# A two-layer hybrid decoder on eight cores: stage A of the next chunk issued during the end of the current one

## The chip, the cores and the metric

The kernel runs on the 8 cores of one Trainium2 chip. Each core takes one of the 8 batch elements and does all of its work alone; the cores exchange nothing. The metric is the device time of the slowest core in microseconds (us). A core has a matrix engine (TensorE, PE in the profile), a vector engine (VectorE, DVE), a scalar engine for activations (ScalarE, ACT), a general one (GpSimd, POOL) and SyncE (SP), which issues transfers. Each engine works through its own queue in order, and semaphores tie the queues together.

## The reference

For one batch element, 16 learned tokens are put ahead of 2048 inputs of 1024 channels, and two layers follow. What matters here is layer 0:

```python
def swa_conv_mixer(h, pos, w_in, sinks, conv_w, conv_b, ln_g, ln_b, w_pw2, w_out):
    q, k, v, g_a, glu_in, g_b = _split(h @ w_in, AB_SPLITS)
    q = apply_rope(q.reshape(b, l, SWA_HEADS, HEAD_DIM), pos)
    k = apply_rope(k.reshape(b, l, SWA_KV_HEADS, HEAD_DIM), pos)
    a = sliding_window_sink_attention(q, k, v, sinks).reshape(b, l, SWA_WIDTH) * jax.nn.silu(g_a)
    u = glu_in[..., :CONV_CHANNELS] * jax.nn.sigmoid(glu_in[..., CONV_CHANNELS:])
    c = jax.nn.silu(layer_norm(causal_depthwise_conv(u, conv_w, conv_b), ln_g, ln_b))
    c = (c @ w_pw2) * jax.nn.silu(g_b)
    return jnp.concatenate([a, c], axis=-1) @ w_out
# layer 0: h = h + rms_norm(swa_conv_mixer(rms_norm(h, pre), ...), post)
# layer 1: the same frame around stick-breaking attention (not touched here)
```

Attention looks at the block of 128 positions itself, the block before it and the block with the learned tokens; the convolution has 31 taps for each of 512 channels.

## The kernel before, in words

All operands stay in SBUF. The padded sequence is 17 blocks of 128 positions. Layer 0 goes through it in chunks of two blocks (256 positions): 9 chunks, the last with one block, so there are 8 places where one chunk follows another. A small recording layer (`Sched`) writes each engine's queue in the order of the Python code and adds a wait for every dependence; nothing is reordered. That is why all instructions of the profile have the line of the helper, L78.

One chunk (`l0_chunk`) has these stages, in the order of the code:

- **Stage A.** Five rope jobs (four for the queries, one for the key): 16 matmuls of 256 columns into one PSUM bank, two VectorE multiplications with cos and sin into `ropeA` and `ropeB`, a GpSimd addition of the two. `ropeA` and `ropeB` exist once, so that the next job's multiplications wait for the addition. Then two gate jobs (16 matmuls, two Silu on ScalarE) and one value job for each block (8 matmuls of 128 columns, one Copy on ScalarE). The cos and sin table of the chunk comes by a transfer into `cs`.
- **Attention.** Four rounds (two blocks, two groups of heads). A round multiplies keys with queries into banks 4, 5 and 6, takes Exp on ScalarE, runs one or two "side" jobs (the projections of the convolution's input and its gate) on TensorE, and multiplies with the values into bank 7.
- **Convolution.** Four groups of 128 channels. VectorE builds diagonal matrices of the taps (eight builds of up to four taps in a group, two buffers), TensorE multiplies them with the input; ScalarE copies the result, its bf16 form and its square; two "statistics" matmuls go into banks 4 and 5. During groups 1 and 2 the two blocks of the next chunk are normalised and transposed into `xnT`.
- **Layer norm** of the 512 channels (ScalarE mean, VectorE variance, ScalarE Ln and Exp, VectorE eight products, ScalarE four Silu), then **pw2**, a 512 by 512 projection (16 matmuls, four VectorE multiplications).
- **Output projection**: 16 matmuls of 512 columns for each block, and the **epilogue** of each block: two Square on ScalarE, Ln and Exp, then two VectorE multiplications (`STT`) into the single buffer `ptmp`, each followed by a GpSimd addition to the residual.

PSUM has 8 banks. Projections and convolution share three in turn, and the output projection takes four of the others:

```python
b_ = [1, 2, 3][pbi[0] % 3]          # next_bank: projections, convolution, pw2
bk = 4 + ti                         # attention: keys times queries, tiles 0 to 2
obanks = [(5, 6), (4, 7)]           # output projection: block 0, block 1
```

## Time and profile before

| what | value |
|---|---|
| time, median of 2 runs | 2406.92 us (2406.51 to 2407.33) |
| time of the profiled execution | 2407.64 us |
| span of its slowest core, from the first to the last instruction | 2406.1 us |
| spans of the eight cores | 2394.3 to 2406.1 us |
| TensorE busy | 1793.5 us, 75% |
| ScalarE busy | 1427.9 us, 59% |
| VectorE busy | 935.3 us, 39% |
| GpSimd busy | 169.8 us, 7% |

The profile is of one execution, on core 5, the slowest. Times in it count from the first instruction of that core. Layer 0 takes the first thousand microseconds or so, of which about the first hundred are mostly the loading of weights; the rest is layer 1. A share of busy time is a mean over both layers. "Granted clock" is the clock that the chip gives TensorE: 1.00 is 2.4 GHz, 0.50 is 1.2 GHz.

### The profile page before, as it was taken

To read this page: it belongs to the slowest core of one execution; us is meant where nothing else is said; L and a number is where in the kernel's file an instruction comes from. 1 tells how busy PE (TensorE), PEld (TensorE's weight loads), DVE (VectorE), ACT (ScalarE), POOL (GpSimd) and SP (SyncE) were. 2 spreads that over 40 slices of the span, in tenths; PEclk is the share of its full clock that TensorE was granted. 3 is DMA by queue.
4 is the path that set the end of the run, shared out by engine and by line. 5 is a ranking of instruction groups with operands and counts; after the bars stand their busy time and mean duration, and the time that the engine had idled before them with its cause. 6 is when DMAs were issued, how large, how long until landed. Compare 5 with 4: busy or idle time off the path is not lost.

```text
span 2406.1 us, 37267 instructions; the slowest of 8 cores (2394.3 to 2406.1 us)
## 1 busy us (share of the span) xinstructions
PE 1793.5 (75%) x10913; PEld 924.7 (38%) x10913; DVE 935.3 (39%) x1843; ACT 1427.9 (59%) x3025; POOL 169.8 (7%) x248
## 2 busy tenths in 40 slices
PE   0468586766767586629879888798887988879886
PEld 0335253444535253426334343343433434333222
DVE  0142524343342524453443434434344343443332
ACT  0125242434424242343988979889698797987962
POOL 2001010010101011010000000000000000000014
PEclk9778787887878797658999999999899999998998
DMA  9600000000000000011001010010100101002002
GB/s 184 148 1 5 1 5 1 5 6 1 5 0 5 1 3 1 1 30 19 1 1 18 1 19 1 1 18 1 19 1 1 19 1 19 1 1 36 1 36 105
DMA packets 21537, 43.59 MB, mean 18 GB/s; under 512 B 2384, under 2 KB 13776, under 8 KB 21344
## 3 DMA queue, kind: packets, MB, share of 16 engines
q0 software_dynamic: 13680, 21.01, 5.9%
q1 hardware_dynamic: 7664, 20.20, 2.6%
q8 instruction: 97, 1.59, 0.3%
q14 instruction: 96, 0.79, 0.1%
HBM read 53.82 MB, written 8.39 MB: 26 GB/s over the span
## 4 chain that ended last, share of the span: by engine, by line
PE 48%; ACT 24%; issue 12%; DVE 8%; SPq 3%; POOL 2%; DMA 1%; ACTq 1%; DVEq 0%; POOLq 0%
PE ps L78 48%; ACT arena L78 24%; DVE arena L78 8%; SPq L93 3%; POOL arena L78 2%; DMA arena<-rope 1%; ACT L78 1%; ACTq L63 1%; DVEq L63 0%; POOLq L112 0%; POOLq L63 0%; SPq L63 0%
## 5 line engine op out<-in xcount | busy, mean ns | idle before, releaser
L78 PE MATMUL ps<-arena 128*128 128x256 bf16 (+7 forms) x10913 | 1793.5, 311 | 596.1 <-DVE arena L78 282.3
L78 PEld LDWEIGHTS ps<-arena 128*128 128x128 bf16 (+2 forms) x10913 | 924.7, 103 | 1464.4 <-issue 1266.0
L78 ACT ACTIVATE arena<-ps 128x512 f32<-128x512 f32 (+5 forms) x1768 | 812.4, 528 | 233.6 <-PE ps L78 211.7
L78 DVE TENSOR_TENSOR arena<-arena 128x512 bf16<-128x512 f32 (+8 forms) x1106 | 624.6, 600 | 436.8 <-ACT arena L78 233.1
L78 ACT ACTIVATE arena<-arena 128x512 bf16<-128x512 f32 (+6 forms) x999 | 480.0, 532 | 101.2 <-DVE arena L78 74.3
L78 ACT ACT_TABLE_LOAD x122 | 156.5, 1283 | 323.7 <-PE ps L78 308.2
L78 DVE TENSOR_TENSOR arena<-ps,arena 128x256 bf16<-128x256 f32 (+7 forms) x322 | 155.2, 498 | 412.6 <-PE ps L78 277.8
L78 ACT ACTIVATE arena<-ps,arena 128x256 f32<-128x256 f32 (+1 forms) x36 | 16.7, 465 | 306.4 <-PE ps L78 306.4
L78 DVE CAST arena<-ps 128x128 bf16<-128x128 f32 (+1 forms) x208 | 69.2, 333 | 272.0 <-PE ps L78 271.1
L78 POOL TENSOR_TENSOR arena<-arena 128x512 f32<-128x512 f32 (+2 forms) x111 | 108.5, 980 | 472.7 <-DVE arena L78 351.6
L93 POOL DMA_DIRECT2D arena<-w x72 | 38.5, 547 | 963.0 <-PE ps L78 961.5
L78 DVE SCALAR_TENSOR_TENSOR arena<-ps,arena 128x512 f32<-128x512 f32 x66 | 49.6, 752 | 99.4 <-POOL arena L78 67.8
L78 DVE TENSOR_SCALAR arena<-ps 128x256 bf16<-128x256 f32 (+1 forms) x72 | 29.5, 410 | 150.7 <-PE ps L78 150.6
L78 DVE TENSOR_SCALAR arena<-arena 128x1024 bf16<-128x1024 f32 x34 | 25.6, 753 | 84.8 <-ACT arena L78 84.8
L78 POOL COPY arena<-arena 128x30 bf16<-128x30 bf16 x36 | 9.7, 268 | 615.9 <-PE ps L78 615.9
L93 POOL DMA_DIRECT2D arena<-wout x16 | 8.9, 576 | 173.1 <-PE ps L78 148.4
L78 ACT ACTIVATION_READ_ACCUMULATOR arena<-ps 128x1 f32 x66 | 12.9, 196 | 0.0
L78 DVE RECIPROCAL arena<-arena 128x4 f32<-128x4 f32 x34 | 6.1, 178 | 3.5
L78 ACT ACTIVATION_READ_ACCUMULATOR arena<-arena 128x1 f32 x34 | 6.4, 188 | 0.0
L93 POOL DMA_DIRECT2D arena<-wpw x4 | 2.2, 621 | 0.0
L93 POOL DMA_DIRECT2D arena<-cst x3 | 1.8, 599 | 3.0 <-issue 2.1
L78 DVE MEMSET arena<- 128x1024 f32 x1 | 0.9, 912 | 1.4 <-PEq L183 1.4
(5 smaller groups left out, 0.8 us busy)
## 6 DMA issues: line engine op xcount, KB each, us to landing
arena<-x SPq DMA_DIRECT2D x16, 512.0 KB, 48.6
arena<-w POOLq DMA_DIRECT2D x64, 128.0 KB, 5.0
out<-arena SPq DMA_DIRECT2D x16, 512.0 KB, 2.6
arena<-w POOLq DMA_DIRECT2D x8, 864.0 KB, 38.7
arena<-wout POOLq DMA_DIRECT2D x16, 256.0 KB, 37.6
arena<-rope SPq DMA_DIRECT2D x8, 256.0 KB, 3.1
arena<-rows SPq DMA_DIRECT2D x2, 512.0 KB, 20.9
arena<-cst POOLq DMA_DIRECT2D x1, 512.0 KB, 8.8
```

What stands on the lines that cost most here:

```text
L63: self.q[eng].append(lambda e, h=h, v=v: e.wait_ge(h, v))
L78: self.q[eng].append(lambda e, name=name, kw=kw, h=h: getattr(e, name)(**kw).then_inc(h, 1))
L93: self.q[eng].append(lambda e, kw=kw, h=h: e.dma_start(**kw).then_inc(h, 16))
```

## The change

Stage A is cut into a list of jobs (`stage_a_jobs`) in its old order: the table's transfer, rope 0 to rope 4, the two gate jobs, the value jobs. For the first chunk the list is run through before the loop. From then on the rest of the chunk (`l0_rest`: attention to epilogue) issues the jobs of the next chunk between its own instructions: the transfer after the second block's norm, rope 0 after the statistics matmuls of convolution group 2, rope 1 after those of group 3, ropes 2 and 3 after Ln and Exp of the layer norm, rope 4 and gate job 0 after its Silu, gate job 1 after the first block's output projection, value job 0 after the second's, value job 1 at once behind it, and then the epilogues. The jobs themselves, their buffers and their banks are as before. The diff also takes out unused early returns (`STG`), which are left out here.

```diff
-            def l0_chunk(b0, nb, nxt=None):
-                t0 = b0 * 128
+            def mk_proj(nb):
                 nt = nb * 128
...
+            def stage_a_jobs(b0, nb):
...
+                def job_rope(i):
+                    def run():
+                        bk = next_bank()
+                        oc_a, oc_b = (C_Q + i, C_QS + i) if i < 4 else (C_K, C_KS)
+                        proj(bk, 0, oc_a)
+                        proj(bk, 256, oc_b)
+                        TT('dve', ropeA[:, 0:nt], bank(bk)[:, 0:nt], cs[:, 0, 0:nt], ALU.mult, [('ps', bk), 'cs'], ['ropeA'])
...
+                jobs.append(job_cs)
                 for i in range(5):
...
+                    jobs.append(job_rope(i))
                 for i in range(0, 4, 2):
...
+                    jobs.append(job_ga(i))
                 for bi in range(nb):
...
+                    jobs.append(job_v(bi))
+                return jobs
+
+            def l0_rest(b0, nb, nxt):
...
+                def pop_next(k):
+                    for _ in range(k):
+                        if nxt_jobs:
+                            nxt_jobs.pop(0)()
...
+                        if i - 1 == nxt[1] - 1:
+                            nxt_jobs.extend(stage_a_jobs(nxt[0], nxt[1]))
+                            pop_next(1)
...
                     MM(bank(5)[:, 0:nt], ones512, ysq[:, i, 0:nt], i == 0, i == 3, [('ysq', i), 'cst'], [('ps', 5)])
+                    if i >= 2:
+                        pop_next(1)
...
                 ACT(rstdc[:, 0:nt], var_sb[:, 0:nt], AF.Exp, ['var'], ['var'], scale=-0.5)
+                pop_next(2)
                 for i in range(4):
                     TT('dve', zt[:, i, 0:nt], acc[:, i, 0:nt], mean_sb[:, 0:nt], ALU.subtract, [('acc', i), 'mean'], [('acc', i)])
...
+                pop_next(2)
                 for oc in range(4):
...
                     outproj_mm((lambda c, bi=bi: mixT[:, c, bi * 128:(bi + 1) * 128]),
                                [('mixT', bi)] + [('mixTc', oc) for oc in range(4)], wout0, 'wout0', obanks[bi])
+                    pop_next(1)
+                pop_next(99)
                 for bi in range(nb):
                     outproj_epi(b0 + bi, junk, ptmp, obanks[bi], sc=8 + 8 * bi)

             l0_norm(0, 2)
+            for job in stage_a_jobs(0, 2):
+                job()
             for b0 in range(0, NB, 2):
                 nb0 = b0 + 2
-                l0_chunk(b0, min(2, NB - b0), (nb0, min(2, NB - nb0)) if nb0 < NB else None)
+                l0_rest(b0, min(2, NB - b0), (nb0, min(2, NB - nb0)) if nb0 < NB else None)
```

In the listings of queue order that follow, `arena` is SBUF, `ps` is PSUM, and a row is an instruction of its engine, with its output and input, the shape of the output and how often it stands in a row.

VectorE before, from the diagonal builds of convolution group 3 (128x512 and 128x384) through the variance and the eight products of the layer norm (128x256 x8), pw2 (x4) and the epilogues to the next chunk's stage A, whose ten rope multiplications open the row of x12:

```order
L78 TENSOR_TENSOR arena<-arena 128x512 x7
L78 TENSOR_TENSOR arena<-arena 128x384
L78 TENSOR_TENSOR arena<-arena 128x256
L78 TENSOR_TENSOR arena<-ps,arena 128x256
L78 TENSOR_TENSOR arena<-arena 128x256 x8
L78 TENSOR_TENSOR arena<-ps,arena 128x256 x4
L78 TENSOR_TENSOR arena<-arena 128x1
L78 SCALAR_TENSOR_TENSOR arena<-ps,arena 128x512 x2
L78 TENSOR_TENSOR arena<-arena 128x1
L78 SCALAR_TENSOR_TENSOR arena<-ps,arena 128x512 x2
L78 TENSOR_TENSOR arena<-ps,arena 128x256 x12
```

VectorE now, from the pair of rope 0 on:

```order
L78 TENSOR_TENSOR arena<-ps,arena 128x256 x2
L78 TENSOR_TENSOR arena<-arena 128x512 x7
L78 TENSOR_TENSOR arena<-arena 128x384
L78 TENSOR_TENSOR arena<-ps,arena 128x256 x2
L78 TENSOR_TENSOR arena<-arena 128x256
L78 TENSOR_TENSOR arena<-ps,arena 128x256 x5
L78 TENSOR_TENSOR arena<-arena 128x256 x8
L78 TENSOR_TENSOR arena<-ps,arena 128x256 x6
L78 TENSOR_TENSOR arena<-arena 128x1
L78 SCALAR_TENSOR_TENSOR arena<-ps,arena 128x512 x2
L78 TENSOR_TENSOR arena<-arena 128x1
L78 SCALAR_TENSOR_TENSOR arena<-ps,arena 128x512 x2
```

Rope 0's pair stands ahead of the builds of group 3, rope 1's ahead of the variance, those of ropes 2 and 3 (in x5, behind the variance's second instruction) ahead of the eight products, and rope 4's ahead of the four multiplications of pw2 (x6).

ScalarE before, from Ln, Exp and the four Silu of the layer norm (x6) through the two epilogues (Square x2, Ln and Exp, twice) and stage A (Silu x4, Copy x2) to the next attention's first Exp (128x512 x3):

```order
L78 ACTIVATE arena<-arena 128x256 x6
L78 ACTIVATE arena<-ps 128x512 x2
L78 ACTIVATE arena<-arena 128x1 x2
L78 ACTIVATE arena<-ps 128x512 x2
L78 ACTIVATE arena<-arena 128x1 x2
L78 ACTIVATE arena<-ps 128x256 x4
L78 ACTIVATE arena<-ps 128x2x64 x2
L78 ACTIVATE arena<-ps 128x512 x3
```

ScalarE now, the same stretch:

```order
L78 ACTIVATE arena<-arena 128x256 x6
L78 ACTIVATE arena<-ps 128x256 x4
L78 ACTIVATE arena<-ps 128x2x64 x2
L78 ACTIVATE arena<-ps 128x512 x2
L78 ACTIVATE arena<-arena 128x1 x2
L78 ACTIVATE arena<-ps 128x512 x2
L78 ACTIVATE arena<-arena 128x1 x2
L78 ACTIVATE arena<-ps 128x512 x3
```

The gates' Silu and the values' Copy stand ahead of the epilogues' Square, not behind them.

TensorE, one piece of the difference, at the end of a chunk (lines with - are before, with + now): before, the last value job and the next attention's first matmul; now, the rest of the first block's output projection (128x512 x15), gate job 1 (128x256 x16), the second block's (128x512 x16), the value jobs (128x128 x16) and the next attention's first matmul:

```order
-L78 MATMUL ps<-arena 128x128 [waits E_act]
-L78 MATMUL ps<-arena 128x128 x7
-L78 MATMUL ps<-arena 128x512 [waits E_pool]
+L78 MATMUL ps<-arena 128x512 x15
+L78 MATMUL ps<-arena 128x256 x16
+L78 MATMUL ps<-arena 128x512 x16
+L78 MATMUL ps<-arena 128x128 x16
+L78 MATMUL ps<-arena 128x512 [waits E_pool,E_act,E_dve]
 L78 MATMUL ps<-arena 128x512 x5
```

The first matmul of attention waited for GpSimd alone; now it waits for ScalarE and VectorE too, and what stands between it and the output projection is one gate job and the value jobs.

## Rows read from the trace of the kernel before

**Rows 1.** The page's first line.

```profile
span 2406.1 us, 37267 instructions; the slowest of 8 cores (2394.3 to 2406.1 us)
```

**Rows 2.** Busy time by stretch, chunk 4 to 5; header names the columns.

```profile
core 5: us, PE busy (x) PEld busy (x) DVE busy (x) ACT busy (x) POOL busy (x), PEclk, DMA share, GB/s
...
613.60:618.40 4.80, 0.00 (x0) 0.00 (x0) 3.45 (x9) 2.94 (x6) 0.00 (x0) 0.64 0.00 0
618.40:623.70 5.30, 4.06 (x17) 2.11 (x18) 2.15 (x6) 1.52 (x3) 0.00 (x0) 0.50 0.02 5
623.70:631.50 7.80, 7.80 (x34) 3.44 (x35) 0.55 (x2) 3.56 (x9) 0.00 (x0) 0.90 0.00 0
631.50:639.00 7.50, 5.22 (x48) 4.44 (x46) 3.35 (x7) 1.19 (x5) 3.87 (x4) 0.99 0.00 1
639.00:648.90 9.90, 9.84 (x81) 8.01 (x81) 3.02 (x8) 2.68 (x7) 4.06 (x6) 0.83 0.10 28
```

**Rows 3.** Timeline of TensorE: start, us, work; in brackets idle before, releaser.

```profile
605.75 1.47 PE L78 MATMUL ps<-arena 128*128 128x256 bf16 x10 [1.23 <-ACT arena L78]
...
610.81 0.96 PE L78 MATMUL ps<-arena 128*128 128x256 bf16 x7 [0.35 <-DVE arena L78]
613.00 0.57 PE L78 MATMUL ps<-arena 128*128 128x256 bf16 x2 [1.23 <-ACT arena L78]
618.48 1.36 PE L78 MATMUL ps<-arena 128*128 128x256 bf16 x3 [4.91 <-ACT arena L78]
...
623.68 13.04 PE L78 MATMUL ps<-arena 128*128 128x512 bf16 x80 [0.68 <-DVE arena L78]
639.06 21.30 PE L78 MATMUL ps<-arena 128*128 128x256 bf16 x180 [2.33 <-DVE arena L78]
```

**Rows 4.** Timeline of VectorE over the same stretch.

```profile
604.24 1.30 DVE L78 TENSOR_TENSOR arena<-arena 128x512 bf16<-128x512 bf16 x2 [0.35 <-PE ps L78]
...
608.43 1.29 DVE L78 TENSOR_TENSOR arena<-arena 128x512 bf16<-128x512 bf16 x2 [0.25 <-PE ps L78]
609.97 1.16 DVE L78 TENSOR_TENSOR arena<-arena 128x512 bf16<-128x512 bf16 x2 [0.25 <-PE ps L78]
613.85 0.43 DVE L78 TENSOR_TENSOR arena<-arena 128x256 f32<-128x256 f32 x1 [2.72 <-ACT arena L78]
...
615.93 3.03 DVE L78 TENSOR_TENSOR arena<-arena 128x256 f32<-128x256 f32 x7 [0.79 <-ACT arena L78]
...
631.11 0.75 DVE L78 SCALAR_TENSOR_TENSOR arena<-ps,arena 128x512 f32<-128x512 f32 x1 [1.98 <-PE ps L78]
...
635.35 0.75 DVE L78 SCALAR_TENSOR_TENSOR arena<-ps,arena 128x512 f32<-128x512 f32 x1 [1.27 <-POOL arena L78]
...
641.99 0.76 DVE L78 TENSOR_TENSOR arena<-ps,arena 128x256 f32<-128x256 f32 x2 [0.97 <-POOL arena L78]
```

**Rows 5.** Timeline of ScalarE over the same stretch.

```profile
617.73 2.20 ACT L78 ACTIVATE arena<-arena 128x256 bf16<-128x256 f32 x4
...
628.18 0.60 ACT L78 ACTIVATE arena<-ps 128x512 bf16<-128x512 f32 x1 [1.09 <-PE ps L78]
...
630.91 0.58 ACT L78 ACTIVATE arena<-ps 128x512 bf16<-128x512 f32 x1
...
631.68 0.60 ACT L78 ACTIVATE arena<-ps 128x512 bf16<-128x512 f32 x1
...
647.38 1.79 ACT L78 ACTIVATE arena<-ps 128x256 bf16<-128x256 f32 x6
649.52 1.28 ACT L78 ACT_TABLE_LOAD   x1 [0.35 <-PE ps L78]
```

**Rows 6.** Timeline of GpSimd over the same stretch.

```profile
604.65 0.34 POOL L78 COPY arena<-arena 128x30 bf16<-128x30 bf16 x1 [13.41 <-PE ps L78]
611.90 0.21 POOL L78 COPY arena<-arena 128x30 bf16<-128x30 bf16 x1 [6.91 <-PE ps L78]
...
641.17 0.72 POOL L78 TENSOR_TENSOR arena<-arena 128x256 bf16<-128x256 f32 x1 [1.00 <-DVE arena L78]
```

More of the change, by code:

```diff
@@ L406, in l0_chunk @@
-                if STG <= 2:
-                    return
-                for i in range(0, 4, 2):
-                    bk = next_bank()
-                    proj(bk, 0, C_GA + i)
-                    proj(bk, 256, C_GA + i + 1)
-                    for u in range(2):
-                        ACT(gaT[:, i + u, 0:nt], bank(bk)[:, u * 256:u * 256 + nt], AF.Silu, [('ps', bk)], [('gaT', i + u)])
-                for bi in range(nb):
-                    bk = next_bank()
-                    for kc in range(8):
-                        MM(bank(bk)[:, 0:128], xnT[:, kc, bi * 128:(bi + 1) * 128], w0[:, kc, C_V * 128:(C_V + 1) * 128],
-                           kc == 0, kc == 7, xkeys + w0keys, [('ps', bk)])
-                    ACT(vext[:, b0 + bi, :, 0:64], bank(bk)[:, 0:128].rearrange('p (g d) -> p g d', g=2), AF.Copy,
-                        [('ps', bk)], [('v', b0 + bi)])
@@ L421, in l0_chunk, with job_cs, job_ga, run @@
-                if STG <= 3:
-                    return
+                return proj, xkeys
+            def stage_a_jobs(b0, nb):
+                t0 = b0 * 128
+                nt = nb * 128
+                proj, xkeys = mk_proj(nb)
+                jobs = []
+                def job_cs():
+                    DMA('sp', 'cs', cs[:, :, 0:nt], rope3[:, :, t0:t0 + nt], writes=['cs'])
+                def job_rope(i):
[5 more added lines that the diff above has]
+                        TT('dve', ropeA[:, 0:nt], bank(bk)[:, 0:nt], cs[:, 0, 0:nt], ALU.mult, [('ps', bk), 'cs'], ['ropeA'])
+                        TT('dve', ropeB[:, 0:nt], bank(bk)[:, 256:256 + nt], cs[:, 1, 0:nt], ALU.mult, [('ps', bk), 'cs'],
+                           ['ropeB'])
+                        if i < 4:
+                            TT('pool', qT[:, i, 0:nt], ropeA[:, 0:nt], ropeB[:, 0:nt], ALU.add, ['ropeA', 'ropeB'], [('qT', i)])
+                        else:
+                            TT('pool', kT[:, t0:t0 + nt], ropeA[:, 0:nt], ropeB[:, 0:nt], ALU.add, ['ropeA', 'ropeB'],
+                               [('kT', b0 + bi) for bi in range(nb)])
+                    return run
+                def job_ga(i):
+                    def run():
+                        bk = next_bank()
+                        proj(bk, 0, C_GA + i)
+                        proj(bk, 256, C_GA + i + 1)
+                        for u in range(2):
+                            ACT(gaT[:, i + u, 0:nt], bank(bk)[:, u * 256:u * 256 + nt], AF.Silu, [('ps', bk)], [('gaT', i + u)])
+                    return run
+                def job_v(bi):
+                    def run():
+                        bk = next_bank()
+                        for kc in range(8):
+                            MM(bank(bk)[:, 0:128], xnT[:, kc, bi * 128:(bi + 1) * 128], w0[:, kc, C_V * 128:(C_V + 1) * 128],
+                               kc == 0, kc == 7, xkeys + w0keys, [('ps', bk)])
+                        ACT(vext[:, b0 + bi, :, 0:64], bank(bk)[:, 0:128].rearrange('p (g d) -> p g d', g=2), AF.Copy,
+                            [('ps', bk)], [('v', b0 + bi)])
+                    return run
+                jobs.append(job_cs)
+                for i in range(5):
+                    jobs.append(job_rope(i))
+                for i in range(0, 4, 2):
+                    jobs.append(job_ga(i))
+                for bi in range(nb):
+                    jobs.append(job_v(bi))
+                return jobs
@@ L423, in l0_chunk @@
+            def l0_rest(b0, nb, nxt):
+                nt = nb * 128
+                proj, xkeys = mk_proj(nb)
+                nxt_jobs = []
+                def pop_next(k):
+                    for _ in range(k):
+                        if nxt_jobs:
+                            nxt_jobs.pop(0)()
                 side = []
@@ L482, in l0_chunk @@
                        [('mixT', bi)])
-                if STG <= 4:
-                    return
                 while side:
                     side.pop(0)()
-                if STG <= 5:
-                    return
                 for i in range(4):
@@ L530, in l0_chunk @@
                        [('mixTc', oc)])
-                if STG <= 7:
-                    return
                 obanks = [(5, 6), (4, 7)]
```

16 lines of the change are left out of this document (removed).

## The prediction

> **What bounds the kernel now.** I read the page first for the span [rows 1], then the busy time by stretch around one place where a chunk follows another, chunk 4 to 5 [rows 2], then each engine's timeline there [rows 3 to 6]. Layer 1 isn't touched; the change can act at the 8 places where one chunk of layer 0 follows another, and I cost one of them and multiply.
>
> In such a place no engine is full. Between convolution group 3 and pw2 TensorE does nothing for 4.91 us but wait for the layer norm on ScalarE and VectorE [rows 3], and the granted clock falls: 0.64 in that stretch, 0.50 during pw2, 0.90 in the next [rows 2]. The output projection and the first three rope jobs then run in one piece of 13.04 us and end at 636.7; there TensorE waits 2.33 us, because VectorE is still in the epilogues and no bank comes free [rows 3]. From 639.06 it works without a gap for 21.30 us: the rest of stage A, and then the first two rounds of attention. The epilogues, a chain of ScalarE, VectorE and GpSimd, run beside stage A and so cost almost nothing now. That is the cover to watch: stage A is what hides them.
>
> Two prices are needed throughout. A matmul of 256 columns at the full clock takes 5.22 / 48 = 0.109 us, by the stretch from 631.5 [rows 2], so a rope or gate job takes 16 x 0.109 = 1.74 us, and one of 512 columns 0.218. A rope job's pair on VectorE takes 0.76 us and the next one's starts 0.97 after it, one turn in 1.73, because GpSimd's addition of 0.72 lies between [rows 4, 6]. TensorE and the turn are equally fast.
>
> **The change part by part**, as the shift of the next attention's first matmul against before.
>
> *What goes.* The output projection ends 5.22 us ahead of the end of its piece, at 636.7 - 5.2 = 631.5 [rows 2, 3]. The first keys-times-queries matmuls end shortly ahead of the table load at 649.52 [rows 5]: two of 512 columns, 0.44, and some 0.2 of signalling put the start at 648.9. All of stage A that stands in this gap of 17.4 us goes.
>
> *Rope 0* stands behind the statistics of group 2. These start at 605.75 and take 0.57 (the same two at 613.00) [rows 3]; rope 0 then ends near 608.1. VectorE's pair stands ahead of group 3's builds and waits for it: until 608.9. Now the first two builds are made at 604.24, while TensorE waits for ScalarE; that cover is lost. Build pairs follow one another every 609.97 - 608.43 = 1.54 us [rows 4], as each waits for TensorE to free its buffer, so the fourth pair starts at 608.9 + 3 x 1.54 = 613.5 in place of 609.97: +3.6. Not below 1.7, the matmuls alone, nor above 4.3, if GpSimd's addition of 0.72 holds a build up.
>
> *Rope 1* stands behind the statistics of group 3 and its pair ahead of the variance: 1.74, 0.1 and 0.76 us after the statistics end at 613.57, then 0.1, where the variance now starts 0.28 after them: +2.4. *Ropes 2 and 3* stand between the variance and the products. Two turns of 1.73 after rope 1's pair, and two products' instructions of 0.43 each, make 4.35 us from that pair to the first normalised group; now that takes from 613.85 to 615.93 + 0.43, 2.5 us. GpSimd's four copies of 0.21 [rows 6] fit between two turns. So 4.35 - 0.1 - 2.5 = +1.8, together +4.2 at the first Silu. Low end 2.4, if both turns were hidden in the wait for Ln and Exp; high end 4.9, with one addition more in the way. Rope 4's matmuls and gate job 0's fall into TensorE's wait for the products, at no cost.
>
> *pw2.* The four Silu still come 0.55 apart (2.20 / 4) [rows 5]. With TensorE busy through the layer norm I take the clock as full. pw2's third output needs the bank of gate job 0, so two more Silu of 0.3 (1.79 / 6) [rows 5]. From start to output projection: 1.75 (three Silu and a signal), 0.8, two times 0.44, 0.67 for the last multiplication: 4.1 in place of 623.68 - 618.48 = 5.2: -1.1. If the clock stays at half, 0.
>
> *Output projection, gate job 1, values*: 32 x 0.218 + 1.74 + about 1.0 (16 matmuls of half the columns) = 9.7 in place of 7.8 [rows 2]: +1.9; +2.7 with the 0.8 that the half clock costs there now.
>
> *The epilogues lose their cover.* ScalarE works in order, and the values' Copy stands ahead of the first Square: 0.2 + 0.3 us after the last value matmul. Square to Square takes 631.68 - 630.91 = 0.77 and the second Square to the first STT 631.11 - 628.18 = 2.93 [rows 4, 5]. Attention's first matmul needs bank 4, which the third STT reads: 635.35 - 631.11 = 4.24 later, 0.75 long. With 0.1: 9.3 us in which TensorE has nothing, in place of the 17.4: -8.1 (ends -7.6 and -8.6, by the 0.5 of Copy and signals).
>
> *The clock behind that wait.* After the 4.91 us of idle time the clock stayed at half for the 5.3 us of the next stretch and 2 x 0.10 x 7.8 = 1.6 of the one behind it, which is 3.4 us of lost work for a full engine. After the 2.33 us it was 0.83 in 9.9 us: 3.4 us at half, 1.7 lost [rows 2]. Attention's first rounds are full [rows 3], so I take the middle, +2.5.
>
> The sum is 3.6 + 4.2 - 1.1 + 1.9 - 8.1 + 2.5 = **+3.0 us** a place, 8 x 3.0 = 24 in all. The last place, whose next chunk is one block, I count like the others. On the profiled execution's 2407.64, which is 0.7 above the median shown, that makes 2431.6; against the median **2431**. The table's transfer stands where it stood in SP's queue and waits only for the last reader of `cs`; nothing for it.
>
> *A rule against the change.* GpSimd's copy at 604.65, beside a pair of builds, took 0.34 us, the one at 611.90 with VectorE idle 0.21; the builds took 1.30 as a pair, beside 1.29 elsewhere [rows 4, 6]. So GpSimd waited and VectorE did not, and my sum has nothing for it. The Trainium skill, "SBUF — State Buffer", section "Who interferes with whom", says that a VectorE instruction with two SBUF inputs and a GpSimd instruction that reads SBUF exclude each other, and that whichever starts second waits for all of the first. By it the additions of ropes 0 and 3, which now lie beside builds and products, could each hold VectorE for 0.72: +1.4 a place, 2443 in all. The trace agrees that there is such a wait; here it shows only GpSimd as the one that waits.
>
> **The rivals.** *Ropes cost only their matmuls* (rope 0 at 1.7, ropes 1 to 3 at 2.4): -0.7 a place, 2402. For it: VectorE has idle time in both stretches. Against it: each pair stands ahead of what TensorE or ScalarE needs next.
>
> *Full clock after the epilogues' wait*: +0.5, 2411. Against it, both idle gaps in the rows cost clock.
>
> *The clock falls before the layer norm, not after it* (slower). Rope 0 and the late builds leave holes around group 3. If TensorE then has the half clock, ropes 1 to 3 take 3.48 each, and as they set the turn, the layer norm waits 3 x 1.74 = 5.2 more: 3.0 + 5.2 = +8.2 a place, 2473. It ends beyond 2% if more than 6.0 a place is lost. For it: the clock falls in this very gap now. Against it: group 3 itself leaves TensorE idle for part of each turn, and its last seven matmuls still took 0.96, a rate that only the full clock allows.
>
> *Attention does not wait for the epilogues* (faster): then 17.3 goes in place of 8.1 and 2.5 of clock isn't lost: -8.7, 2338. Only if bank 4 came free early; the queue order shows the wait.
>
> **How the numbers follow.** Forecast 0.60, cheap ropes 0.14, no clock loss 0.08, clock lost early 0.13, no epilogue wait 0.05. A change within 2%, 48 us, is about what a measurement of this kernel cannot tell from none. Faster 0.05, within 2% 0.82, slower 0.13. All high ends together make 4.3 + 4.9 + 0 + 2.7 - 7.6 + 3.4 = +7.7, 2469; the range stops at +7, **2463**, as they hardly meet, and leaves out the early clock loss. Below it takes in the cheap ropes with the epilogue's low end: -0.7 - 0.5 = -1.2, **2398**.
>
> **What would show it.** In the profile after: group 3's first build behind a 0.76 us pair; the variance about 6 us later after group 2 than now; no idle time of 4.9 us ahead of pw2; instead an idle time of TensorE of 8 to 10 us after the values, ended by VectorE, with the half clock behind it. The forecast is wrong if that wait is under 6 us, or if the clock is at half between group 3 and pw2.

## The result, and the profile after

The changed kernel took 2454.78 us (median of 11 runs), the kernel before on the same chips 2407.07 (median of 10). The ratio is 1.0181, with a 95% interval of 1.0151 to 1.0212: slower, by 0.0181 x 2407 = 43.6 us or 5.45 us for each of the 8 places where one chunk follows another. The ratios leave out executions in which a whole die was disturbed, so they differ a little from the quotient of two medians. The forecast was +24 in all, 3.0 a place. The interval reaches past 2%, so it stays open whether the change is over or under the 2% that the forecast's chances speak of.

The first line of the page after, beside that of before [rows 1]:

```profile
span 2452.9 us, 36988 instructions; the slowest of 8 cores (2430.7 to 2452.9 us)
```

Core 6 is the slowest here. TensorE's timeline on it, from the statistics of convolution group 2 in chunk 4 to the attention of chunk 5, answers to [rows 3]:

```profile
627.02 3.67 PE L78 MATMUL ps<-arena 128*128 128x256 bf16 x18 [1.23 <-ACT arena L78]
632.36 0.60 PE L78 MATMUL ps<-arena 128*128 128x256 bf16 x4 [1.68 <-DVE arena L78]
633.50 1.20 PE L78 MATMUL ps<-arena 128*128 128x256 bf16 x8 [0.54 <-DVE arena L78]
...
639.71 9.31 PE L78 MATMUL ps<-arena 128*128 128x256 bf16 x82 [1.22 <-ACT arena L78]
649.99 0.62 PE L78 MATMUL ps<-arena 128*128 128x256 bf16 x2 [0.97 <-DVE arena L78]
...
655.02 9.54 PE L78 MATMUL ps<-arena 128*128 128x512 bf16 x63 [1.06 <-DVE arena L78]
673.67 0.58 PE L78 MATMUL ps<-arena 64*128 64x512 bf16 x1 [9.10 <-DVE arena L78]
```

The row of 627.02 is the statistics of group 2 and rope 0 (2 + 16 matmuls). At 632.36 group 3 starts, late and in short pieces, as its builds come late. The row of 639.71 holds the statistics of group 3 (2 matmuls), ropes 1 to 4 (64) and gate job 0 (16): TensorE works through the layer norm, and the idle time ahead of pw2 is 0.97 us where it was 4.91. The row of 655.02 is the output projection with gate job 1 and the value jobs, and behind it the engine has nothing for 9.10 us.

VectorE over the same stretch [rows 4]:

```profile
630.86 0.76 DVE L78 TENSOR_TENSOR arena<-ps,arena 128x256 f32<-128x256 f32 x2 [5.70 <-PE ps L78]
631.53 2.42 DVE L78 TENSOR_TENSOR arena<-arena 128x512 bf16<-128x512 bf16 x3
642.21 0.76 DVE L78 TENSOR_TENSOR arena<-ps,arena 128x256 f32<-128x256 f32 x2 [4.36 <-PE ps L78]
642.88 0.42 DVE L78 TENSOR_TENSOR arena<-arena 128x256 f32<-128x256 f32 x1
...
647.03 3.29 DVE L78 TENSOR_TENSOR arena<-arena 128x256 f32<-128x256 f32 x7 [0.17 <-DVE arena L78]
...
672.77 0.75 DVE L78 SCALAR_TENSOR_TENSOR arena<-ps,arena 128x512 f32<-128x512 f32 x1 [1.27 <-POOL arena L78]
```

Rope 0's pair has been waited for during 5.70 us, and the builds of group 3 start right behind it. The variance (642.88) stands behind rope 1's pair. The last row is the third STT, which frees bank 4: it ends at 673.52, and attention starts at 673.67.

ScalarE [rows 5], with the copies of group 2 and 3, the four Silu, and the two values' Copy (128x128) ahead of the first Square:

```profile
625.89 0.48 ACT L78 ACTIVATE arena<-ps,arena 128x256 f32<-128x256 f32 x1 [11.27 <-PE ps L78]
638.59 0.47 ACT L78 ACTIVATE arena<-ps,arena 128x256 f32<-128x256 f32 x1 [11.41 <-PE ps L78]
...
649.10 2.08 ACT L78 ACTIVATE arena<-arena 128x256 bf16<-128x256 f32 x4
...
664.66 0.77 ACT L78 ACTIVATE arena<-ps 128x128 bf16<-128x128 f32 x2 [0.17 <-PE ps L78]
```

The busy time by stretch of the same core [rows 2]:

```profile
core 6: us, PE busy (x) PEld busy (x) DVE busy (x) ACT busy (x) POOL busy (x), PEclk, DMA share, GB/s
625.80:632.30 6.50, 3.63 (x18) 2.28 (x18) 1.44 (x4) 1.20 (x3) 0.48 (x1) 0.74 0.00 0
632.30:638.50 6.20, 4.68 (x31) 2.47 (x31) 4.80 (x7) 0.00 (x0) 0.50 (x1) 1.00 0.00 0
638.50:650.00 11.50, 9.28 (x83) 8.00 (x83) 6.01 (x16) 4.60 (x9) 2.86 (x7) 1.00 0.01 1
650.00:655.00 5.00, 3.44 (x16) 1.99 (x18) 2.70 (x7) 1.71 (x5) 0.73 (x1) 0.67 0.19 52
664.60:673.60 9.00, 0.00 (x0) 0.00 (x0) 2.48 (x5) 4.91 (x14) 2.18 (x2) 0.73 0.00 1
```

And one stretch of the kernel before, from the copy of group 2 to that of group 3, for comparison with the first two lines above:

```profile
core 5: us, PE busy (x) PEld busy (x) DVE busy (x) ACT busy (x) POOL busy (x), PEclk, DMA share, GB/s
604.60:611.80 7.20, 4.78 (x33) 2.73 (x33) 4.69 (x8) 1.20 (x3) 0.34 (x1) 1.00 0.00 0
```

Group 3 took 7.2 us from copy to copy at the full clock; now the same stretch takes 12.7, and its first half has the clock at 0.74.

**The place as a sum.** Statistics of group 2 to statistics of group 3: 639.71 - 627.02 = 12.69, before 7.25: +5.4 (forecast +3.6). From there to the first Silu: 649.10 - 639.71 = 9.39, before 4.73: +4.7 (forecast +4.2). The first Silu to pw2's start: +0.1. pw2: 655.02 - 649.99 = 5.03, before 5.20: -0.2 (forecast -1.1). Output projection to the last value matmul: 9.54 where 7.8 stood: +1.7 (forecast +1.9). Then 673.67 - 664.56 = 9.1 where the gap was 17.4: -8.3 (forecast -8.1). Attention thus starts 3.5 us late where 0.5 was forecast, ahead of the clock's cost behind the wait.

This chunk is not typical, though. The next table has the means over the seven places between full chunks (core 6 after, core 5 before). The marks are the starts of ScalarE's copies, like the two shown above, of its first Silu, of the output projection, and of attention.

| stretch | before, us | after, us | moved | forecast |
|---|---|---|---|---|
| group 2's copy to group 3's (rope 0) | 7.39 | 12.47 | +5.1 | +3.6 |
| from there to the first Silu (ropes 1 to 3) | 5.86 | 11.49 | +5.6 | +4.2 |
| from there to the output projection (pw2) | 5.82 | 5.35 | -0.5 | -1.1 |
| from there to attention's first matmul | 24.74 | 19.18 | -5.6 | -6.2 |
| from there to the next chunk's group 0 | 35.99 | 36.78 | +0.8 | +2.5 |
| group 0's copy to group 2's | 28.62 | 29.04 | +0.4 | 0 |

Together they make 5.9 us a place where 3.0 was forecast; over all eight cores the six are +4.9, +6.0, -0.8, -5.0, +0.7 and +0.2. So the 2.9 us missed on this core are 1.5 at rope 0, 1.4 in the layer norm, 0.6 in each of the next two stretches and 0.4 in the last, less 1.7 by which the clock behind the wait was forecast too dear.

The chunk costed differs from most in the layer norm. In 45 of the 56 places (eight cores, seven places) the way from group 3's copy to the first Silu takes about 12.2 us (11.6 to 12.8), and in 11, this chunk's among them, 10.5 or 10.6. The 82 matmuls that took 9.31 us in the row of 639.71 take 10.97 on the same core between chunks 1 and 2:

```profile
299.51 10.97 PE L78 MATMUL ps<-arena 128*128 128x256 bf16 x82 [1.23 <-ACT arena L78]
```

The clock in that layer norm was 0.86 and in the costed one 1.00, as the first two of these rows show. The other two are the costed chunk's attention to group 0, in two parts:

```profile
core 6: us, PE busy (x) PEld busy (x) DVE busy (x) ACT busy (x) POOL busy (x), PEclk, DMA share, GB/s
298.38:310.57 12.19, 10.94 (x82) 8.81 (x82) 5.23 (x14) 3.70 (x8) 2.86 (x7) 0.86 0.01 1
638.59:649.10 10.51, 9.27 (x82) 7.95 (x82) 5.22 (x14) 3.70 (x7) 2.86 (x7) 1.00 0.01 2
673.67:688.00 14.33, 13.25 (x98) 8.85 (x100) 2.79 (x7) 8.37 (x12) 2.18 (x2) 0.81 0.01 2
688.00:708.99 20.99, 15.17 (x106) 8.58 (x107) 8.71 (x20) 9.99 (x16) 0.00 (x0) 0.92 0.00 0
```

Before the change the same two parts were the other way round, the first at the full clock and the second low (core 5, columns as above):

```profile
648.74:663.00 14.26, 11.94 (x106) 8.52 (x104) 3.04 (x10) 10.15 (x16) 0.00 (x0) 0.99 0.01 2
663.00:685.36 22.36, 18.38 (x105) 9.63 (x103) 7.51 (x16) 9.61 (x14) 0.00 (x0) 0.70 0.00 0
```

So this stretch had lost clock before the change too, and here it became shorter, 35.3 us in place of 36.6. In 13 of the 56 places the clock is low through all of it, 0.67 to 0.74, and it takes 38 to 40 us; before the change none took over 37.

### The profile page after: what moved, and what is told of

It reads as the page before. It is cut to its first block, busy times and chain, and to the rows that moved or that the text cites. A ratio compares the mean times of both kernels' runs of the same rounds, so it can differ in the third digit from the quotient of the medians.

```text
span 2452.9 us, 36988 instructions; the slowest of 8 cores (2430.7 to 2452.9 us)
## 1 busy us (share of the span) xinstructions
PE 1780.3 (73%) x10780; PEld 928.7 (38%) x10913; DVE 941.3 (38%) x1843; ACT 1406.1 (57%) x3009; POOL 168.9 (7%) x248
## 4 chain that ended last, share of the span: by engine, by line
PE 48%; ACT 24%; issue 13%; DVE 8%; SPq 2%; POOL 2%; DMA 1%; ACTq 1%; DVEq 0%; POOLq 0%
PE ps L78 48%; ACT arena L78 23%; DVE arena L78 8%; SPq L93 2%; POOL arena L78 2%; DMA arena<-rope 1%; ACT L78 1%; ACTq L63 1%; DVEq L63 0%; POOLq L112 0%; POOLq L63 0%; SPq L63 0%
## 5 line engine op out<-in xcount | busy, mean ns | idle before, releaser
L78 PE MATMUL ps<-arena 128*128 128x256 bf16 (+5 forms) x10780 | 1780.3, 311 | 656.1 <-DVE arena L78 355.0
L78 ACT ACTIVATE arena<-ps 128x512 f32<-128x512 f32 (+6 forms) x1768 | 812.4, 526 | 303.8 <-PE ps L78 284.0
L78 DVE TENSOR_TENSOR arena<-arena 128x512 bf16<-128x512 f32 (+8 forms) x1106 | 631.8, 605 | 458.6 <-ACT arena L78 260.0
L78 ACT ACT_TABLE_LOAD x106 | 136.0, 1283 | 256.3 <-PE ps L78 222.7
```

Of the source, the lines that this page charges most:

```text
L78: self.q[eng].append(lambda e, name=name, kw=kw, h=h: getattr(e, name)(**kw).then_inc(h, 1))
```

## The experiments

The theories are these: **Q**, the loss comes from two places in the queues, rope 0 ahead of group 3's builds and the epilogues behind the rest of stage A, by the terms of the forecast as the trace corrects them. **C**, beside that, the holes around rope 0 cost TensorE its clock, and that is what the forecast lacks. **N**, the rival in each run: the edit finds no time, because another wait takes its place. All diffs are against the changed kernel, all ratios against the kernel before, and "gained" is the ratio's distance from 1.0181, times 2407 us. Counts such as "54 of 56" and means over all cores are of the profiled execution of each kernel, eight cores and seven places. The intervals of "rope 0's pair behind the first builds" and "matmuls in the wait" overlap that of the change, so that by the times alone these two gains are not sure.

| kernel | median us | ratio, 95% interval | gained, us |
|---|---|---|---|
| the change | 2454.78 | 1.0181 (1.0151 to 1.0212) | |
| rope 0 behind group 3 | 2419.42 | 1.0023 (0.9995 to 1.0052) | 38.0 |
| rope 0's pair behind the first builds | 2451.64 | 1.0146 (1.0096 to 1.0196) | 8.4 |
| epilogues first | 2391.09 | 0.9904 (0.9863 to 0.9945) | 66.7 |
| matmuls in the wait | 2443.72 | 1.0127 (1.0089 to 1.0165) | 13.0 |
| both places undone | 2360.83 | 0.9782 (0.9734 to 0.9829) | 96.0 |
| gate jobs alone in the layer norm | 2405.40 | 0.9982 (0.9951 to 1.0013) | 47.9 |
| matmuls in the hole of rope 0 | 2436.77 | 1.0105 (1.0066 to 1.0143) | 18.3 |
| both undone, matmuls behind the values | 2367.88 | 0.9847 (0.983 to 0.9863) | 80.4 |
| both undone, other banks | 2337.88 | 0.9720 (0.9698 to 0.9741) | 111.0 |

**Rope 0 behind group 3.**

```diff
-                    if i >= 2:
-                        pop_next(1)
+                    if i == 3:
+                        pop_next(2)
```

> Rope 0 is issued after the statistics of group 3, together with rope 1, not after those of group 2. Theory Q (queue places): rope 0's pair ahead of the builds of group 3 is the term that I sized too small; without it the distance from group 2's copy to group 3's goes from 11.4 to 13.6 us back to 7.25, and the layer norm waits one turn of 1.73 more, so 3 to 4.5 us a place come back: 2419 to 2431. Rival C (clock): the time above the forecast is the half clock, wherever it falls, and moving one job does not bring it back: 2445 or more.

2419.42 us, as Q expected. The copies of group 2 and 3 on core 0 (ScalarE's timeline), 8.06 us apart where they were 12.7 (expected 7.25; the mean over all cores is 7.97):

```profile
606.17 0.47 ACT L78 ACTIVATE arena<-ps,arena 128x256 f32<-128x256 f32 x1 [11.26 <-PE ps L78]
...
614.23 0.47 ACT L78 ACTIVATE arena<-ps,arena 128x256 f32<-128x256 f32 x1 [6.77 <-PE ps L78]
```

The place of this one job is worth 38.0 / 8 = 4.8 us a place, net of what rope 0 costs in the layer norm.

**Epilogues first.** The epilogues' code stands right behind the two output projections; gate job 1 and the values follow.

```diff
-                    pop_next(1)
-                pop_next(99)
                 for bi in range(nb):
                     outproj_epi(b0 + bi, junk, ptmp, obanks[bi], sc=8 + 8 * bi)
+                pop_next(99)
```

> Both epilogues are issued right after the two output projections, and gate job 1 and the value jobs behind them. Theory Q: the epilogues lost their cover because their Square stood behind the values' Copy; TensorE's wait ahead of attention falls from 9.1 us to 1.5 to 2.5, and about 7 us a place come back: 2390 to 2405, no slower than before the change. Rival L: the gate's Silu and the values' Copy, now late on ScalarE and behind a table load each, hold up attention's Exp instead, and under half comes back: 2425 or more.

2391.09 us, faster than before the change. TensorE on core 0: the wait ahead of attention is 2.12 us.

```profile
631.54 10.13 PE L78 MATMUL ps<-arena 128*128 128x512 bf16 x63 [1.06 <-DVE arena L78]
643.79 0.37 PE L78 MATMUL ps<-arena 64*128 64x512 bf16 x1 [2.12 <-DVE arena L78]
```

The same jobs, with the long chain issued first and gate job 1's and the values' 32 matmuls beside it, win 66.7 / 8 = 8.3 us a place, 7.0 of it in the wait.

**Both places undone** (the two diffs together).

> The two edits that gave most together: rope 0 issued with rope 1 after group 3, and both epilogues issued right after the two output projections, ahead of gate job 1 and the value jobs. Theory Q (queue places): the two losses are separate, so the gains add: 36 and 64 us below the change, 2350 to 2367, clearly faster than before the change. Rival C (clock): what is saved in one place is lost again at the half clock in another, as the pair moved behind two builds showed; then no better than the epilogues alone, 2380 to 2395.

2360.83 us. The gains add: 38.0 + 66.7 = 104.7 against 96.0, within the intervals. So the two are separate.

**Rope 0's pair behind the first builds.** The matmuls of rope 0 stay; its VectorE pair and addition are written in group 3, behind the first matmuls there.

```diff
+                        if i == 0 and defer[0]:
+                            pend.append(lambda: evac(bk))
+                        else:
+                            evac(bk)
...
+                        if j0 == 4 and pend:
+                            pend.pop(0)()
```

> Rope 0's matmuls stay, but its pair on VectorE stands behind the first two builds of group 3. Theory Q: the lost cover of these two builds is the price, not the matmuls; the distance from group 2's copy to group 3's falls to 9 to 9.5 us, 2.5 to 4 us a place come back: 2423 to 2435. Rival C: rope 0's matmuls and the clock around them set the distance, it stays over 11, and the time stays at 2445 or more.

2451.64 us: Q missed it. The distance did fall, to 9.80 in each full chunk on core 2, and the clock around group 3 was full, but it was lower in the next attention (core 2, windows):

```profile
core 2: us, PE busy (x) PEld busy (x) DVE busy (x) ACT busy (x) POOL busy (x), PEclk, DMA share, GB/s
623.10:633.00 9.90, 6.64 (x49) 4.29 (x49) 5.73 (x10) 1.30 (x4) 0.98 (x1) 1.00 0.00 0
...
669.00:680.00 11.00, 11.00 (x72) 7.33 (x72) 1.52 (x5) 6.11 (x10) 0.97 (x1) 0.75 0.01 1
```

Attention's first 100 matmuls took 15.18 us on this core, 14.19 on core 5 of the changed kernel. Over all cores, the layer norm ran at the full clock in 54 of 56 places, and group 2's copy to attention's start was won 4.9 us a place; but from there to group 0's copy it took 39.1 us where the change had 36.5, over 38 in 40 places of 56. So 2.6 of the 4.9 were lost again. The end of the program behind the last chunk's group 3, nearly all of it layer 1, which the edit doesn't touch, took 9 us longer in this execution than in that of the change (mean of the cores); why isn't shown.

**Matmuls in the hole of rope 0.** 14 matmuls of 256 columns behind rope 0, ahead of group 3, whose result nothing reads; the output is unchanged.

```diff
+                    if i == 2 and nxt is not None:
+                        bk = next_bank()
+                        for _ in range(14):
+                            MM(bank(bk)[:, 0:nxt[1] * 128], w0[:, 0, 0:128], xnT[:, 0, 0:nxt[1] * 128], True, True, w0keys, [('ps', bk)])
```

> The changed kernel with 14 more matmuls of 256 columns, whose result nothing reads, behind rope 0's, where TensorE waits for rope 0's pair and the first build (1.7 us). Theory C (clock): the hole costs clock in group 3 and the layer norm; with it filled group 2's copy to group 3's takes 11.4 us everywhere in place of 11.4 to 13.6, and 1 to 3 us a place come back: 2431 to 2447. Theory Q: the clock won here is lost behind the epilogues' wait, or the distance does not change: 2450 or more.

2436.77 us: more work, less time, as C expected. On core 5 the distance of group 2 to 3 is 11.34 in five of the seven places, not in all. More came back in the layer norm, which ran at the full clock in 53 of 56 places, in the change in 11: over all cores 0.6 us a place from group 2 to 3, 2.2 from there to attention, and 0.6 was lost behind attention's start. TensorE's timeline on core 5, with the filled row:

```profile
620.37 6.18 PE L78 MATMUL ps<-arena 128*128 128x256 bf16 x36 [1.22 <-ACT arena L78]
```

**The addition beside the builds.** Two kernels moved rope 0's GpSimd addition, each with one execution. The first only wrote it behind group 3's builds in the code. As GpSimd had nothing else in that stretch, it ran as before, so the run says nothing of the question.

> The changed kernel with rope 0's addition on GpSimd issued behind all builds of group 3, so that it no longer lies beside the first three. If the two engines exclude each other, the three builds behind rope 0's pair take 1.95 us in place of 2.42, and the second group of four matmuls waits less; if the 2.42 has another cause, it stays. The time of the whole should move by less than 5 us either way.

The second keeps that and makes the addition wait for the last two builds as well; this is the line that differs:

```diff
-                            TT('pool', qT[:, i, 0:nt], ropeA[:, 0:nt], ropeB[:, 0:nt], ALU.add, ['ropeA', 'ropeB'], [('qT', i)])
+                            TT('pool', qT[:, i, 0:nt], ropeA[:, 0:nt], ropeB[:, 0:nt], ALU.add,
+                               ['ropeA', 'ropeB'] + ([('dg', 0), ('dg', 1)] if i == 0 and b0 > 0 else []), [('qT', i)])
```

> The changed kernel with rope 0's addition on GpSimd made to wait for group 3's last build (it is given the two build buffers as further inputs to wait for; what it computes is the same). The run before this one moved the addition in the code, but not past anything in GpSimd's queue, so that it still ran beside the builds. If the two engines exclude each other, the three builds behind rope 0's pair now take 1.95 us in place of 2.42 and the addition 0.72 to 0.78 in place of 0.98; if VectorE's 2.42 has another cause, it stays.

VectorE's and GpSimd's timelines, first of the kernel that only rewrote (core 4), then of the one that waits (core 2):

```profile
406.08 2.42 DVE L78 TENSOR_TENSOR arena<-arena 128x512 bf16<-128x512 bf16 x3
406.37 0.98 POOL L78 TENSOR_TENSOR arena<-arena 128x256 bf16<-128x256 f32 x1 [65.58 <-DVE arena L78]
```

```profile
403.50 1.28 DVE L78 TENSOR_TENSOR arena<-arena 128x512 bf16<-128x512 bf16 x2
405.04 1.29 DVE L78 TENSOR_TENSOR arena<-arena 128x512 bf16<-128x512 bf16 x2 [0.25 <-PE ps L78]
410.33 0.73 POOL L78 TENSOR_TENSOR arena<-arena 128x256 bf16<-128x256 f32 x1 [72.12 <-PE ps L78]
```

Side by side, three builds take 2.42 and the addition 0.98; apart, two builds take 1.28 (three would be 1.94, estimated as 1.28 x 3/2) and the addition 0.73. Each held the other: 0.48 us for VectorE, 0.25 for GpSimd. What it costs the place shows where the clock is full: the copies of groups 2 and 3 are then 10.81 us apart (core 3, below), and 11.35 with the addition beside the builds (core 6 of the change, same place).

```profile
169.06 0.47 ACT L78 ACTIVATE arena<-ps,arena 128x256 f32<-128x256 f32 x1 [10.86 <-PE ps L78]
...
179.88 0.47 ACT L78 ACTIVATE arena<-ps,arena 128x256 f32<-128x256 f32 x1 [9.53 <-PE ps L78]
```

The time of this one execution was 2433.8, 20 us below that of the kernel that only rewrote, where under 5 was expected. By the trace only 0.3 us a place of it lie between groups 2 and 3; 1.6 lie between there and attention, as the layer norm ran at the full clock in 38 of 56 places in place of 10. Why so small a shift changes the clock there stays open; the run was not repeated.

**Matmuls in the wait.** 72 matmuls behind the epilogues' code, ahead of attention, whose result nothing reads; the output is unchanged.

```diff
+                if nxt is not None:
+                    bk = next_bank()
+                    for _ in range(72):
+                        MM(bank(bk)[:, 0:nxt[1] * 128], w0[:, 0, 0:128], xnT[:, 0, 0:nxt[1] * 128], True, True, w0keys, [('ps', bk)])
```

> 72 more matmuls of 256 columns, whose result nothing reads, are issued behind the value jobs, so that TensorE works through most of its wait ahead of attention (7.9 us of 9.1 at the full clock). Theory Q with my term for the clock: the wait is as long, but attention starts at the full clock, 2 to 2.5 us a place come back: 2435 to 2439. Rival N: the clock behind the wait costs nothing that ends last, because attention's rounds wait for ScalarE too: 2450 to 2460.

2443.72 us, between the two: 13.0 / 8 = 1.6 us a place, where the forecast's clock term was 2.5. The windows are first of this kernel (core 7), then of the changed one (core 5): attention's first 100 matmuls, and the 61 behind them.

```profile
core 7: us, PE busy (x) PEld busy (x) DVE busy (x) ACT busy (x) POOL busy (x), PEclk, DMA share, GB/s
674.37:685.98 11.61, 11.61 (x100) 8.19 (x100) 2.50 (x7) 8.37 (x12) 2.18 (x2) 1.00 0.00 1
688.29:698.32 10.03, 9.93 (x61) 5.81 (x61) 1.19 (x4) 7.12 (x11) 0.00 (x0) 0.83 0.01 2
```

```profile
671.14:685.33 14.19, 14.19 (x100) 8.95 (x100) 2.51 (x7) 8.37 (x12) 2.18 (x2) 0.80 0.01 2
687.64:696.08 8.44, 8.43 (x61) 4.96 (x61) 1.19 (x4) 7.12 (x11) 0.00 (x0) 1.00 0.00 0
```

The first 100 win 2.6 us, as forecast; the next 61 give 1.6 of it back, at 0.83 in place of 1.00, and to group 0's copy 0.4 is left, 35.1 us in place of 35.5. Most places look like this one. The mean of 1.6 comes from elsewhere: from the places where attention was at 0.74 and took 38 us or more, 13 of 56 in the change and 1 here, and from the last, shorter place (2.8 us).

**Gate jobs alone in the layer norm**: ropes and values all behind the epilogues, only the two gate jobs ahead of pw2.

```diff
+                for i in range(0, 4, 2):
+                    jobs.append(job_ga(i))
                 for i in range(5):
                     jobs.append(job_rope(i))
-                for i in range(0, 4, 2):
-                    jobs.append(job_ga(i))
...
-                    if i >= 2:
-                        pop_next(1)
...
-                pop_next(2)
...
-                    pop_next(1)
-                pop_next(99)
                 for bi in range(nb):
                     outproj_epi(b0 + bi, junk, ptmp, obanks[bi], sc=8 + 8 * bi)
+                pop_next(99)
```

> Only the two gate jobs, which need nothing of VectorE, are issued ahead of pw2; the five ropes and the value jobs stay behind the output projection and the epilogues, as before the change. Theory Q: the layer norm keeps its VectorE, the epilogues keep their cover, and 3.5 us of matmuls leave the end of the chunk; pw2 waits up to 0.8 for two banks: 3 to 5 us a place less than before the change, 2367 to 2385. Rival: stage A's ropes and epilogues set the end by VectorE and GpSimd, not by TensorE, so that nothing is gained against before: 2400 to 2412.

2405.40 us, a miss, and slower than with both places undone, which keeps ropes 0 to 3 in the layer norm. The profiled execution took 2426 us, 21 above the median, and its cores lay far apart, from 2379.8 us (core 5, mean granted clock 0.904) to 2424.7 (core 0, 0.861). Core 5 alone is where the kernel was expected. On it the way from group 2's copy to attention, between chunks 1 and 2, takes 41.05 us in place of 44.13, at the low end of the 3 to 5 us that were expected. But from attention to group 0's copy its places take 32.9 to 39.7 us, before the change 34.5 to 36.6 (two of its stretches, columns as above):

```profile
318.65:358.37 39.72, 33.43 (x207) 19.18 (x207) 10.56 (x26) 18.35 (x27) 0.00 (x0) 0.74 0.03 8
537.39:570.33 32.94, 27.10 (x207) 16.82 (x207) 10.65 (x26) 18.36 (x28) 0.00 (x0) 0.95 0.03 9
```

So what was won ahead of attention is lost behind its start, and it isn't shown that ropes in the layer norm are a loss by themselves. What sets the clock in attention stays open.

**Both undone, and the rest of the wait.** Two kernels went on from "both places undone", whose wait ahead of attention was 2.47 us. The first put 18 matmuls that nothing reads behind the value jobs, which leaves the output unchanged.

> The fastest kernel so far (rope 0 late, epilogues first; 2361) with 18 more matmuls of 256 columns, whose result nothing reads, in the 2.5 us that TensorE still waits ahead of attention. Theory C (clock): this wait, short as it is, costs the full clock in attention's first round, where 100 matmuls take 13.2 us in place of the 11.5 to 11.6 at the full clock; 1 to 1.7 us a place come back: 2347 to 2353. Rival N: as short a wait costs nothing: 2358 to 2364.

2367.88 us, outside both. The added matmuls took the next bank of the three, which gate job 1's Silu still had to read, so that they waited 3.01 us for ScalarE and held attention up. The time does not decide what the run was made for. By the trace, over all cores, the output projection to attention took 2.9 us a place longer than with both undone, and attention to group 0's copy 2.0 less, so the clock that C spoke of was there to win. TensorE, core 3:

```profile
624.87 13.68 PE L78 MATMUL ps<-arena 128*128 128x256 bf16 x118 [3.01 <-ACT arena L78]
```

The second gives the output projection other banks, so that attention's first bank (4) is read by the first STT:

```diff
-                obanks = [(5, 6), (4, 7)]
+                obanks = [(4, 5), (7, 0)]
```

> The fastest kernel so far with the output projection in other banks: the first block's in 4 and 5, the second's in 7 and 0, so that attention's first matmul needs the first STT and not the third. Theory Q: the rest of the wait, 2.5 us, was the third STT; it goes, and with it the clock that it costs: 2.4 to 4 us a place, 2328 to 2342. Rival: the second matmul's bank 5 needs the second STT, and the values' bank 7 the third, so that the wait only moves: 2352 to 2362.

2337.88 us, the fastest: 0.972 of before (0.9698 to 0.9741), and 0.0062 x 2407 = 15 us below both places undone. TensorE, core 5:

```profile
688.55 11.63 PE L78 MATMUL ps<-arena 128*128 128x512 bf16 x70 [0.68 <-DVE arena L78]
700.91 9.79 PE L78 MATMUL ps<-arena 128*128 128x256 bf16 x94 [0.73 <-ACT arena L78]
```

The row of 70 matmuls runs from the output projection through the values (64) into attention's first six: no wait is left between them. Over all cores, 2.2 us a place were won from the output projection to attention, and none behind it (36.8 us to group 0's copy, with both undone 36.7): the wait went, as Q expected, but its share of the clock did not come back.

## Why the prediction was right in its sign and short in its size

**Right.** The time lies in the range, on the forecast's side of the kernel before. TensorE waits 9.10 us behind the values, ended by VectorE's third STT (forecast 9.3), and the clock is low behind it (0.81). The 4.91 us ahead of pw2 are gone. The variance follows its statistics by 642.88 - 639.71 = 3.17 us, before 0.85: +2.3, as rope 1 was costed. That the epilogues lose their cover was the step that decided the sign: 66.7 us come back when they get it again. That the size is not further off is partly luck, as the clock term behind the wait, too dear by 1.7, covers part of the terms that were too small.

**The step that failed is the clock ahead of attention, taken as full.** "With TensorE busy through the layer norm I take the clock as full" was said of pw2, and the terms of ropes 0 to 3 and of the output projection use the full clock too. Where it was full, the sum holds: between chunks 2 and 3 on core 6, group 3's copy to attention takes 33.84 us, before 36.91 (core 5), which is -3.1, and 4.2 - 1.1 + 1.9 - 8.1 = -3.1 (the layer norm is 0.5 over its term there, the way from the output projection to attention 0.4 under). On the mean it is -0.4. In most places the clock was 0.86 from group 2 to 3 and again in the layer norm, where 12.2 us were taken in place of 10.5, and about 0.8 in the stretch of pw2. Matmuls put into the hole behind rope 0 brought the layer norm back to the full clock in 53 of 56 places, and 18.3 us with it. So the hole that the change makes around rope 0 costs clock there; it was in the forecast only as a rival.

**Rope 0's term, "+3.6",** measured 5.1 on the mean of core 6, and 5.4 in the chunk costed, above its own high end of 4.3. Two things were missing. The first is the clock: the copies lie 11.35 us apart where it stays full, 4.1 more than 7.25, but 11.9 to 12.1 in the ordinary places and up to 13.6; the row of 627.02 shows 18 matmuls in 3.67 us, 0.204 each, where 0.109 is the full rate. The second is GpSimd's addition, which did hold the builds, by 0.48 us. Without it, and at the full clock, the copies lie 10.81 us apart, which is +3.6. The Trainium skill, "SBUF — State Buffer", section "Who interferes with whom", says that the two engines exclude each other so, and the trace agrees with it here; the forecast had set it aside because the pair of builds beside GpSimd's copy [rows 4, 6] was not longer. But that copy came second, inside a build, and so showed one side of the exclusion alone. By the page's rule, with the full 0.72 of the addition for rope 0, the term would have been 3.6 + 0.72 = 4.3, an estimate.

**Ropes 1 to 3, "+4.2",** came to +4.7 in the chunk costed, at the full clock, and to +5.6 on the mean. In the costed chunk 0.26 of the 0.5 more are in the seven products, 3.29 us in place of 3.03 [rows 4]: rope 3's addition on GpSimd lies beside them, from 646.67 to 647.45, and the product that starts at 647.03 took 0.69 where that of 642.88 took 0.42. The two additions together held VectorE for about 0.75 us (0.48 and 0.27), where the forecast's "+1.4 a place" took the full length of both; no run moved rope 3's. (Two turns and two products are 4.32 by the forecast's own figures, not 4.35; that moves nothing.)

**pw2, "-1.1", came to -0.2** in the chunk costed, where the clock was 0.67 in it, and to -0.5 on the mean. At the full clock, as between chunks 2 and 3 on core 6, the first Silu to the output projection takes 4.7 us in place of 5.8, the -1.1 forecast.

**"Clock behind that wait", +2.5,** had the right size for the first 100 matmuls (2.6) and is wrong for the stretch. "Attention's first rounds are full" is a right reading of the kernel before, but the rows end there: TensorE then waited 2.3 us, and from there to group 0's copy the clock was 0.70. The change moved the low part forward: in ordinary places the stretch became about 1 us shorter, in 13 of 56 it became longer, and the mean is +0.8. The rival "full clock after the epilogues' wait" was false of the first 100 matmuls, though its term of 0 is nearer to this mean than 2.5.

**The rival "clock falls before the layer norm"** came true in part in most places: the clock was at half into rope 1, which cost 1.7 us and not 5.2, as ropes 2 and 3 were at the full clock again. The reason given against it, that group 3's last matmuls ran at the full rate before, was read off a group without the hole that the change makes.

**The rival "ropes cost only their matmuls"** was wrong: even at the full clock rope 0 cost 4.1 and ropes 1 to 3 cost 4.7, where it had 1.7 and 2.4.

**The rival "attention does not wait for the epilogues"** was false of the change and true of the last experiment. Its price, 2338 us, is what that kernel took, though by other steps: it also undoes rope 0's place.

**What stays open.** No run shows why the clock around rope 0 and in attention takes one course in one place and another in the next, with the same instructions: on core 6 of the change 11.35 to 13.6 us from group 2 to 3, and 35.3 to 40 from attention to group 0.

## What to carry to other kernels

When the next stage's work is moved forward, look at two things: what waits behind each moved instruction on VectorE's, ScalarE's and GpSimd's in-order queues, and what the moved work was hiding where it stood. Issue the chain with long latency first (here the epilogues) and the independent filler behind it, and give the bank that the next stage needs first to what is read first: the same jobs took 2455, 2391, 2361 and 2338 us by order and banks alone. A filler only fills if its own bank is free. And read more than one place before a term is called right: the chunk costed here was one of the 11 in 56 whose layer norm had the full clock.

## What the runs showed of the hardware that was not expected

A clock won in one place can be lost in the next: with the wait filled, attention's first 100 matmuls had 1.00 in place of 0.80, and the 61 behind them 0.83 in place of 1.00. With group 3 and the layer norm at the full clock, the next attention was at 0.75. Nor did a stretch that started at the full clock keep it: before the change attention's first 14 us were at 0.99, with no wait ahead of them, and the 22 us behind them, after a wait of 2.3 us, at 0.70.

The eight cores, which run the same program on data of the same shape, ended the same execution between 2430.7 us (mean granted clock 0.892) and 2452.9 us (0.877). Of these 22 us, 13 arose behind the last chunk's group 3, which is nearly all layer 1, where the two kernels are the same: 1388.5 us at a clock of 0.946 on core 5, 1401.8 at 0.931 on core 6. In the kernel before the cores lay between 2394.3 and 2406.1 [rows 1], in the fastest one between 2330.5 and 2335.7.

VectorE and GpSimd, both reading SBUF, lengthened each other: 0.48 us on three builds, 0.25 on the addition.

The change also removed two table loads a place on ScalarE, as the gates' Silu now follow the layer norm's: 122 loads of 1283 ns became 106, and its busy time fell from 1427.9 to 1406.1 us. That saved nothing that shows here: "epilogues first" has all 122 loads again and is 67 us faster.
